# Four of eight gate weight units multiplied between the steps of the SSM input stage

## The edit

Units 0 to 3 of the gates are multiplied inside the SSM input stage, one half in each of its first eight steps, behind the two modulation units; units 4 to 7 stay where the gates were. Their banks are 6 and 7 instead of 4 and 5, and the modulation sums use banks 2 and 3. The order of the weight loads, the rounds, the splits and the sigmoids follows. `gate_rows` moves from gate unit 1 to gate unit 5.

```diff
--- before.py
+++ after.py
@@ -53,8 +53,8 @@
 PREP_SIN = 5
 PREP1 = 6
 MODS = [(0, 0), (0, 1), (0, 3), (0, 4), (0, 2), (0, 5), (1, 0), (1, 1), (1, 2), (1, 3), (1, 4), (1, 5)]
-MOD_SUM = (0, 1, 4, 5, 2, 3, 2, 3, 2, 3, 2, 3)
-MOD_COL = (2, 3, 6, 7, 6, 7, 6, 7, 6, 7, 6, 7)
+MOD_SUM = (0, 1, 4, 5, 2, 2, 2, 2, 2, 2, 2, 2)
+MOD_COL = (2, 3, 6, 7, 3, 3, 3, 3, 3, 3, 3, 3)
 MOD_ROW = (0, 1, 2, 2, 2, 3, 2, 3, 2, 3, 2, 3)
 KIND = {0: 0, 1: 1, 3: 2, 4: 3}
 PI_PARTS = (6.28125, 0.0019353071693331003, 1.0253131677018246e-11)
@@ -162,8 +162,9 @@
                 mods(8 + 4 * hf, 12 + 4 * hf)
             rows(("q", l, hf), w, 4 * hf, 4, 0, 512)
         for i in range(8):
-            if i == 2:
-                mods(16 * (l + 1), 16 * (l + 2))
+            if i in (3, 4, 5, 6):
+                m0 = 16 * (l + 1)
+                mods(m0 + (0, 6, 10, 14)[i - 3], m0 + (6, 10, 14, 16)[i - 3])
             rows(("gate", l, i), w, 0, 8, 1280 + 256 * i, 256)
         rows(("glu", l), a["w_glu"][l], 0, 4, 0, 512)
         for nb in range(2):
@@ -597,22 +598,26 @@
                         ins = nc.tensor.transpose(bank(b)[:, j * P:(j + 1) * P], QS[:, t, j * P:(j + 1) * P], EYE)
                     banks.end(ins, ("qT", l, t))
 
+            def gate_half(l, i, f):
+
+                c0 = 0 if l == 0 else CTX
+                w = unit(("gate", l, i))
+                key = ("gate", l, i, f)
+                banks.begin(pe, key, 6 + f)
+                for k in range(KT):
+                    ins = mm3(bank(6 + f)[:, 0:N - c0], lambda x, q: w[q][:, k, f * P:(f + 1) * P],
+                              lambda x, q: HT[:, x, k, c0:N], k == 0, k == KT - 1)
+                if f == 0:
+                    banks.end(ins, key)
+                else:
+                    banks.end_unit(ins, key, U[("gate", l, i)])
+
             def gates(l):
-                c0 = 0 if l == 0 else CTX
-                for i in range(8):
-                    if i == 1:
+                for i in range(4, 8):
+                    if i == 5:
                         gate_rows(l)
-                    w = unit(("gate", l, i))
                     for f in range(2):
-                        key = ("gate", l, i, f)
-                        banks.begin(pe, key, 4 + f)
-                        for k in range(KT):
-                            ins = mm3(bank(4 + f)[:, 0:N - c0], lambda x, q: w[q][:, k, f * P:(f + 1) * P],
-                                      lambda x, q: HT[:, x, k, c0:N], k == 0, k == KT - 1)
-                        if f == 0:
-                            banks.end(ins, key)
-                        else:
-                            banks.end_unit(ins, key, U[("gate", l, i)])
+                        gate_half(l, i, f)
 
             def attention(l):
                 banks.released(pe, ("kT", l))
@@ -710,6 +715,7 @@
                             banks.end(ins, ("gt", l, q, r))
                         for m in range(2 * q, 2 * q + 2):
                             mod_unit(m0 + m)
+                        gate_half(l, q // 2, q % 2)
                     if q >= 1:
                         p = q - 1
                         for r in range(2):
@@ -1138,6 +1144,18 @@
                     banks.wait(act, ("uc", l, q))
                     banks.release(nc.scalar.activation(UC[:, 8 * q:8 * q + 8, :].rearrange("p a b -> p (a b)"),
                                                        banks_t[6 + q % 2][:, :], ACT.Copy), ("uc", l, q))
+                def gate_out(i, f):
+                    banks.wait(act, ("gate", l, i, f))
+
+                    if i == 0:
+                        act.wait_ge(u_stored[f], 32 * (l + 1))
+                    else:
+                        act.wait_ge(g_stored[f], 16 * (8 * l + i))
+                    banks.release(nc.scalar.activation(STG[:, f, c0:N], banks_t[6 + f][:, 0:N - c0], ACT.Sigmoid),
+                                  ("gate", l, i, f))
+                    banks.released(act, ("gate", l, i, f))
+                    act.dma_start(gscr[l, 2 * i + f, :, c0:N], STG[:, f, c0:N]).then_inc(g_stored[f], 16)
+
                 for q in range(9):
                     if q < 8:
                         if q >= 2:
@@ -1157,22 +1175,17 @@
                             ACT.Copy).then_inc(v_fwd, 1)
                     if q % 2 == 1:
                         mod_copy(4 * (l + 1) + q // 2)
-
-                for i in range(8):
+                    if q in (0, 2, 4, 7):
+                        round_to(U[("gate", l, (q + 1) // 2 + 2 - q // 7)])
+                    if q >= 1:
+                        gate_out((q - 1) // 2, (q - 1) % 2)
+
+                for i in range(4, 8):
                     round_to(U[("gate", l, i)] + 2)
                     for f in range(2):
-                        banks.wait(act, ("gate", l, i, f))
-
-                        if i == 0:
-                            act.wait_ge(u_stored[f], 32 * (l + 1))
-                        else:
-                            act.wait_ge(g_stored[f], 16 * (8 * l + i))
-                        banks.release(nc.scalar.activation(STG[:, f, c0:N], banks_t[4 + f][:, 0:N - c0], ACT.Sigmoid),
-                                      ("gate", l, i, f))
-                        banks.released(act, ("gate", l, i, f))
-                        if (i, f) == (1, 0):
+                        gate_out(i, f)
+                        if (i, f) == (5, 0):
                             gate_rows(l)
-                        act.dma_start(gscr[l, 2 * i + f, :, c0:N], STG[:, f, c0:N]).then_inc(g_stored[f], 16)
 
                 act.wait_ge(ld_sink, 16 * (l + 1))
                 pairs = att_pairs(l)
@@ -1693,6 +1706,8 @@
                         v_back(l, q - 2)
                     if q >= 3 and q % 2 == 1:
                         mod_columns(4 * (l + 1) + q // 2 - 1)
+                    if q in (1, 3, 5):
+                        split_to(U[("gate", l, q // 2 + 2)])
                 v_back(l, 6)
                 v_back(l, 7)
                 mod_columns(4 * (l + 1) + 3)
```

## The computation

```python
h_l = _modulate(_rmsnorm(x, norm_g[l, 0]), mod_l[0], mod_l[1])
q_l, k_l, v_l, u_l, ga_l, gb_l = _split_proj(h_l @ w_in[l])
...
o_l = _latent_window_attention(q_lh, k_lh, _heads(v_l, N_KV_HEADS), k_c, v_c, attn_sink[l])
y_l, y_c = _bidir_ssm(u_l, u_c, a_bar, b_bar, c_mat, ssm_d[l], not last)
s_l = _glu(y_l, w_glu[l], b_glu[l])
m_l = sigmoid(ga_l) * (o_l @ w_pa) + sigmoid(gb_l) * (s_l @ w_pb)   # then @ w_o
...
mod_l = jnp.split((cond_lat @ w_mod[l] + b_mod[l])[:, None, :], 6, axis=-1)
```

## The kernel as it stood

| | |
|---|---|
| median of 3 runs | 2518.6 us (2516.54 to 2519.58) |
| profiled execution, time | 2520.75 us |
| profiled execution, span | 2518.9 us |
| mean granted TensorE clock | 0.915 |
| TensorE busy | 2128.4 us (84%) |
| VectorE busy | 1620.5 us (64%) |
| ScalarE busy | 1160.2 us (46%) |
| GpSimd busy | 302.1 us (12%) |

### Profiler output for the unedited kernel

How to read it: one execution, slowest core, us unless ns; L and a number is a source line. 1 busy time by engine, 2 the same in 40 slices (tenths; PEclk the granted TensorE clock), 3 DMA queues, 4 the chain that set the end, 5 groups by cost and what they waited for, 6 DMA issues and landing times.

```text
span 2518.9 us, 29433 instructions
## 1 busy us (share of the span) xinstructions
PE 2128.4 (84%) x10959; PEld 1714.8 (68%) x10959; DVE 1620.5 (64%) x1815; ACT 1160.2 (46%) x1126; POOL 302.1 (12%) x321
## 2 busy tenths in 40 slices
PE   4979866686989999589746769999999999999994
PEld 1657746575777777467535658787878787878783
DVE  3483375255355544655742478888888888888886
ACT  2222241224212222323412347777777777777774
POOL 2025920011100000023930110000000000000000
PEclk9979987797999999789967879999999999999997
DMA  8556201351722222157113549999999999999993
GB/s 265 193 203 205 97 1 43 93 199 52 234 84 79 89 90 94 67 187 255 61 24 117 179 174 385 348 381 340 381 338 387 332 391 337 384 341 378 339 387 120
DMA packets 251783, 544.76 MB, mean 216 GB/s; under 512 B 13896, under 2 KB 66976, under 8 KB 251552
## 3 DMA queue, kind: packets, MB, share of 16 engines
q1 hardware_dynamic: 231968, 487.69, 54.3%
q0 software_dynamic: 8176, 32.25, 4.0%
q10 hardware_dynamic: 11552, 23.64, 2.5%
HBM read 519.38 MB, written 27.30 MB: 217 GB/s over the span
## 4 chain that ended last, share of the span: by engine, by line
PE 66%; DVE 11%; ACT 6%; issue 5%; DMA 5%; POOL 4%; SPq 2%; ACTq 0%; DVEq 0%; POOLq 0%
PE bank L459 57%; ACT split L1029 3%; DMA raw<-in_w_mod 2%; DVE split L1417 2%; PE bank L491 2%; SPq L2245 2%; POOL ssm_state L2121 1%; PE bank L721 1%; PE bank L916 1%; POOL scan_tmp L2117 1%; POOL scan_tmp L2116 1%; DVE block_in_f L1884 1%; POOL scan_tmp L2119 1%; DVE norm_tmp L1584 1%; DVE YA L1841 1%
## 5 line engine op out<-in xcount | busy, mean ns | idle before, releaser
L1417 DVE TENSOR_TENSOR split<-raw,split 128x2048 fp32r<-128x2048 f32 x221 | 511.1, 2322 | 360.0 <-ACT split L1029 359.2
L459 PE MATMUL bank<-split,block_in 128*128 128x512 f32 x2688 | 643.6, 396 | 23.9 <-DVE block_in L1422 16.1
L459 PEld LDWEIGHTS bank<-split,block_in 128*128 128x128 f32 x2688 | 505.7, 190 | 136.3 <-issue 19.9
L1029 ACT ACTIVATE split<-raw 128x2048 fp32r<-128x2048 f32 x221 | 422.4, 1916 | 236.4 <-PE bank L459 224.9
L459 PE MATMUL bank<-HT,split 128*128 128x512 f32 (+1 forms) x1824 | 382.5, 372 | 7.4 <-DVE HT L1422 3.7
L459 PEld LDWEIGHTS bank<-HT,split 128*128 128x128 f32 x1824 | 322.1, 192 | 65.5 <-DVE HT L1422 4.1
L459 PE MATMUL bank<-split,block_hidden 128*128 128x512 f32 x1344 | 314.9, 390 | 0.0
L459 PEld LDWEIGHTS bank<-split,block_hidden 128*128 128x128 f32 x1344 | 251.5, 188 | 52.4
L459 PE MATMUL bank<-split,HT 128*128 128x512 f32 (+1 forms) x816 | 179.6, 383 | 29.9 <-DVE HT L1422 25.0
L459 PEld LDWEIGHTS bank<-split,HT 128*128 128x128 f32 x816 | 148.1, 202 | 63.4 <-DVE HT L1422 26.1
L459 PE MATMUL bank<-split,hidden 128*128 128x512 f32 x528 | 130.8, 407 | 16.1 <-DVE YA L1872 15.3
(11 more groups left out here) (339 smaller groups left out, 2292.6 us busy)
## 6 DMA issues: line engine op xcount, KB each, us to landing
raw<-in_w_exp_up SPq DMA_DIRECT2D x56, 1024.0 KB, 7.9
raw<-in_w_mod SPq DMA_DIRECT2D x48, 1024.0 KB, 6.7
raw<-in_w_exp_down SPq DMA_DIRECT2D x48, 1024.0 KB, 7.2
raw<-in_w_exp_gate SPq DMA_DIRECT2D x40, 1024.0 KB, 7.4
raw<-in_w_in SPq DMA_DIRECT2D x26, 1024.0 KB, 5.3
exp_small<-in_w_exp_gate SPq DMA_DIRECT2D x24, 1024.0 KB, 7.4
exp_tok<-in_w_exp_gate SPq DMA_DIRECT2D x24, 1024.0 KB, 7.6
exp_x<-in_w_exp_up SPq DMA_DIRECT2D x24, 1024.0 KB, 7.5
```

The costliest lines, as they stand in the source:

```text
L459: ins = nc.tensor.matmul(outp, lhs(x, w), rhs(x, w), start=start and j == 0, stop=stop and j == 2)
L1029: nc.scalar.activation(split[:, slot, 0, :], src, ACT.Copy).then_inc(w_round, 1)
L1417: V_.tensor_tensor(split[:, slot, 1, :], src, split[:, slot, 0, :].bitcast(F), ALU.subtract).then_inc(w_split, 1)
```

## Forecast, written ahead of the run

GpSimd's scan, starting only after the last input step, was taken to hold back attention's first output copy. Layer 0 loses 6 us and layer 1 8 us: 2518.6 + 6 + 8 = 2532.6, say 2532 us, range 2519 to 2545.

## Timing with the edit

Change in run time: +1.8%.

The changed kernel takes 2562.9 us (median of 4 runs, 2559.75 to 2566.05) against 2517.57 us before (median of 4 runs): a ratio of 1.018, 95% interval 1.0162 to 1.0197. It is 45 us slower, where 14 us slower were forecast. The profiled execution spans 2563.7 us at a mean granted clock of 0.907.

What follows compares the result with a forecast made beforehand.

Steps and rivals of the forecast that it cites:

- The direction: Whole kernel: slower, likeliest 2532 us; chances slower 0.75, within 0.2% 0.14, faster 0.11.
- the path over the scan: GpSimd's scan starts after the last input step, later than before; attention's first output copy waits: layers lose 6 and 8 us.
- the growth of the input stages: Eight gate halves in the input steps lengthen the stage by about 28 us in layer 0, 13 us in layer 1.
- That the scan is what counts: Before attention's first output copy: the scan has 15 us of slack in layer 0 and none in layer 1.
- What fewer splits beside the scan give back: Scan on GpSimd: two to four fewer VectorE splits under it return 4 to 8 us in layer 0, 5 in layer 1.
- The subtraction in layer 0: Layer 0's input stage: of 43.5 us of moved halves, about 15 us fill weight waits and some low clock.
- the 10 us: Layer 1's input stage: of 23 us of moved halves, 10 us would be filled, leaving growth of about 13 us.
- The gates that end earlier: Later gate stage: layer 0's gates end about 15 us earlier; in both layers gates that end earlier only wait longer.
- The case for the other side: Dense gate matmuls lift the clock; steps grow by only 20 and 5 us, layer 0 gains about 6: 2512 us; faster 0.11.

## Afterwards

### Why the prediction was wrong

The direction and the path over the scan held; the time, 2532 us in a range up to 2545, did not: the kernel takes 2562.9 us. The step that failed is the growth of the input stages, put at 28 and 13 us and measured at 44 and 30.5 us. The two errors come to 34 us, and the total missed by 31.

**The main cause.** The SSM scan on GpSimd starts only after the last input step, and attention's first output copy waits for its end. Four gate units inside the steps lengthen the input stage from 67.1 to 111.3 us in layer 0 and from 65.4 to 95.9 us in layer 1, and the scan starts that much later. With the scan's work left out of both kernels, whose stages stay as long (65.5 and 110.8 us in layer 0), the change costs 10.5 us (2503.64 against 2493.11 us); with it, 45 us.

**That the scan is what counts: right.** The prediction gave the scan 15 us of slack in layer 0 and none in layer 1. Attention's first output copy is now 21.5 us later in layer 0, which is 43.6 us of later start, less 15.5 us of slack, less 6.5 us by which the scan got shorter (105.3 to 98.8 us). Layer 1 adds 22 us: a stage 30.5 us longer, less 7.0 us of shorter scan, less 1.4 us between the layers.

**What fewer splits beside the scan give back: right.** A split is VectorE's writing of the low part of a weight unit. Forecast were 4 to 8 us in layer 0 and 5 in layer 1, measured 6.5 and 7.0. In layer 0 eight splits fell under the scan before and five after. The two runs that kept the old order of loads had scans of 104 us in layer 0, the one with the gate units loaded in the steps and few matmuls 98.7 us. Seven scan operations of 448 or 512 columns took over 3 us before, five after; the others take 1.2 to 1.7 us. Operations of both kinds in GpSimd's timeline of the changed kernel (start us, us):

```profile
272.98 3.21 POOL L2134 TENSOR_TENSOR scan_tmp<-scan_tmp 128x512 f32<-128x512 f32 x1
276.27 3.57 POOL L2136 TENSOR_TENSOR ssm_state<-ssm_state,scan_tmp 128x512 f32<-128x512 f32 x1
...
282.76 1.29 POOL L2134 TENSOR_TENSOR scan_tmp<-scan_tmp 128x512 f32<-128x512 f32 x1
```

VectorE's timeline of the same kernel at the same time:

```profile
271.50 3.55 DVE L1430 TENSOR_TENSOR split<-raw,split 128x2048 fp32r<-128x2048 f32 x1 [7.23 <-ACT split L1035]
275.42 2.92 DVE L1430 TENSOR_TENSOR split<-raw,split 128x2048 fp32r<-128x2048 f32 x1 [0.37 <-ACT split L1035]
```

The operation on line 2134 takes 3.21 us beside a split and 1.29 us alone. By the Trainium skill, "SBUF — State Buffer", on who interferes with whom, a VectorE instruction with two SBUF inputs contends with a GpSimd instruction that reads SBUF; a split is one, and the trace agrees.

**The growth of the stages: the step that failed.** The prediction took the time of the moved gate halves and subtracted what they would fill: 43.5 less 15 us in layer 0, and 23 less 10 us in layer 1, the three further loads included. It had 28 and 13 us; measured were 44 and 30.5 us.

- The subtraction in layer 0 is the term that failed. The eight halves took 46.6 us in the steps and the stage grew by 44.2: about 2 us were filled, not 15. TensorE's idle time was 10.0 us before and 9.5 us after. Only 3.5 us of it had been waits for loads, which became 2.4; the rest are hand-overs from ScalarE and VectorE, such as the 1.15 us before each of four modulation sums, and they recur with the matmuls in place. The granted clock rose only from 0.81 to 0.87. Read as shares of the two levels (1.2 and 2.4 GHz), that is an estimated 67 x 0.38 = 25 us at the low level before and 111 x 0.26 = 29 us after: the low stretches stayed, the added time came on top.
- In layer 1 the 10 us failed in the same way and more was added. The halves took 25.8 us and the stage grew by 30.5: the waits for loads rose from 2.6 to 7.4 us.
- It sized the halves from the dense gate stage: 5.44 us and an estimated 2.9 us. In the steps they took 46.6 and 25.8 us, against 43.5 and 23: 3 us of each miss.
- It saw three more MB to be landed but not what a gate unit does to the ring. The unit holds one of three raw buffers until VectorE has split it, and that split has a fixed place in VectorE's program. In layer 1 of the changed kernel a gate unit is rounded at 1165.90 us and then split, the next load is issued at 1170.15 us, and the modulation unit that it brings can be multiplied only at 1179.15 us. With the gate units loaded but 3 of 24 matmuls left, the stages still took 98.4 and 84.9 us. With all the matmuls, on units already split, they took 105.5 and 81.1 us. With neither they took 70.3 and 68.2 us. Either part alone keeps most of the growth in layer 0, where the loads come on top of the matmuls by only 6 us; in layer 1 the growth over the kernel with neither is 28 us, of which the matmuls alone make 13 and the loads on top of them 15.

By the Trainium skill, "DMA: Bandwidth & Descriptors", in the rules for kernel authors, a DMA is to be issued early and its semaphore waited for late. The trace agrees: with the gate units loaded in the steps and few matmuls, where the ring allowed an issue only after the use of an earlier unit, two loads of 7.5 us in layer 0 stood on the chain of waits.

**The gates that end earlier: wrong in size, and worth nothing.** The prediction let layer 0's gates end 15 us earlier and wait, and those of layer 1 end earlier too. In layer 0 their end did not move: attention's first score matmul starts at 305.76 us before and 305.74 us after. With so little idle time filled there was no gain to be had even without a scan. In layer 1 the gates' end moved back: attention's matmuls start 14 us later, counted from the start of the input stage (1217.87 less 1105.99 us before, 1252.04 less 1126.02 us after). With the scan left out of both kernels, the last output copy there came 8.4 us later (1266.64 against 1258.23 us).

**The case for the other side** was that dense matmuls lift the clock, so that the stages grow by only 20 and 5 us. The clock of the stage rose a little (0.81 to 0.87 in layer 0, 0.82 to 0.84 in layer 1), and the stages grew by 44 and 30.5 us.

### What to carry to other kernels

Before moving work in front of a hand-over, ask which engine starts at that hand-over and how much slack it has; here a gate matmul largely hid under the scan while it stood behind the last input step, and cost about its full length ahead of it. An engine that is "waiting" 10 us in a stage is not room for 44 us of work, and even the 10 us may be hand-overs that recur. A weight unit that must be rounded and split holds its buffer far longer than one used straight from it, so in a ring of three its neighbours are issued later, with less time to land before they are used.

### What the runs showed of the hardware

Pauses for loads cost twice. With the gate units loaded and split in the steps but only 3 of 24 matmuls for each half, TensorE stood before loads for 15.3 us in layer 0's stage, and the granted clock over the stage was 0.69 (0.81 before). After pauses of 5.4, 2.9 and 3.1 us, 8 modulation instructions took 1.93 us, where they take 1.07 us at the full level; after one of 2.5 us they still took 1.06 us. The Trainium skill, "TensorE: Matmul & The Clock Gate", under what's actually happening, puts it that "the default state is throttled, and activity releases the throttle"; the trace agrees, the clock falling where the engine has to pause. That kernel thereby kept 98.4 us of stage with only 76 us of busy time, much of it at the low level. Against the changed kernel, the halves in layer 0's steps took 36 us less (46.6 to 10.5), but TensorE was idle 12 us longer and the rest of its work took 11 us longer. So removing seven eighths of the moved matmuls returned just 13 us of layer 0's stage.
